# GpSimd's scale and shift of the normed rows start once all transposed tiles are out of PSUM

**Trace summary.** The page is one execution under the profiler, slowest core; times in us unless marked ns, Lnnn a source line. Parts: engine busy times, 40 slices in busy tenths (PEclk is TensorE's granted clock), DMA queues, the critical chain, the costliest instruction groups (busy, mean ns, idle before and its releaser), DMA issues. The chain is left out here.

```text
span 2194.1 us, 26300 instructions
## 1 busy us (share of the span) xinstructions
PE 1955.5 (89%) x10170; PEld 1279.7 (58%) x10170; DVE 574.5 (26%) x1003; ACT 453.2 (21%) x726; POOL 127.1 (6%) x141
## 2 busy tenths in 40 slices
PE   6999999999997869993799989999889999899882
PEld 5877778777785738882354454554545545445440
DVE  4223336835551763336100000000000000000006
ACT  3223332233331541123011100101101101011013
POOL 0000001000000100006000000000000000000001
PEclk9999999999998979996799999999999999999995
DMA  6332233433321823225599999999999999999975
GB/s 207 115 125 105 105 120 121 142 115 134 117 88 64 337 83 133 96 77 229 224 404 419 426 419 419 419 420 425 421 419 419 419 419 427 419 419 419 419 302 231
DMA packets 161274, 593.62 MB, mean 271 GB/s; under 512 B 17126, under 2 KB 54674, under 8 KB 108050
## 3 DMA queue, kind: packets, MB, share of 16 engines
q1 hardware_dynamic: 142422, 526.54, 60.3%
q0 software_dynamic: 12112, 46.70, 5.6%
q10 hardware_dynamic: 6704, 19.93, 2.3%
HBM read 544.33 MB, written 48.79 MB: 270 GB/s over the span
## 5 line engine op out<-in xcount | busy, mean ns | idle before, releaser
L1568 PE MATMUL mbank<-gu,xT 128*64 128x512 f32 x2048 | 466.2, 609 | 56.2 <-DMA gu<-in_w_up 55.5
L1568 PEld LDWEIGHTS mbank<-gu,xT 128*64 128x64 f32 x2048 | 146.6, 140 | 370.1 <-issue 270.9
L294 PE MATMUL bank<-xhi,whi 128*128 128x512 f32 x704 | 283.5, 403 | 1.0 <-ACT head L440 1.0
L294 PE MATMUL bank<-xlo,whi 128*128 128x512 f32 x704 | 276.1, 392 | 0.0
L294 PE MATMUL bank<-xhi,wlo 128*128 128x512 f32 x704 | 275.5, 391 | 0.0
L1679 PE MATMUL mbank<-gain,hT 128*128 128x128 f32 x2048 | 233.9, 275 | 0.0
L1679 PEld LDWEIGHTS mbank<-gain,hT 128*128 128x128 f32 x2048 | 231.2, 192 | 0.0
L1582 PE MATMUL mbank<-dn,hid_sb 128*64 128x512 f32 x1024 | 226.8, 595 | 0.0
L1808 DVE TENSOR_TENSOR act_sig<-mbank,act_sig 128x256 f32<-128x256 f32 x32 | 13.6, 425 | 775.8 <-ACT act_sig L1761 775.8
L510 DVE TENSOR_TENSOR wlo<-raw,whi 128x2048 fp32r<-128x2048 f32 x52 | 119.2, 2292 | 205.9 <-ACT whi L395 205.6
L294 PEld LDWEIGHTS bank<-xhi,whi 128*128 128x128 f32 x704 | 132.9, 189 | 40.3 <-issue 14.2
(11 more groups left out here) (311 smaller groups left out, 1757.8 us busy)
## 6 DMA issues: line engine op xcount, KB each, us to landing
dn<-in_w_down SPq DMA_DIRECT2D x64, 2048.0 KB, 13.0
gu<-in_w_gate SPq DMA_DIRECT2D x128, 1024.0 KB, 23.9
gu<-in_w_up SPq DMA_DIRECT2D x128, 1024.0 KB, 26.4
raw<-in_w_in SPq DMA_DIRECT2D x52, 1024.0 KB, 4.9
oraw<-in_w_out SPq DMA_DIRECT2D x16, 1024.0 KB, 5.0
gain<-in_ple_gate_w SPq DMA_DIRECT2D x16, 1024.0 KB, 21.0
scratch_yb<-gain ACTq DMA_DIRECT2D x64, 256.0 KB, 6.4
scratch_yb<-zeros SPq DMA_DIRECT2D x7, 1024.0 KB, 17.0
```

The lines of the kernel that those rows point to most:

```text
L294: last = pe.matmul(acc[t][:], b[:, kk, cut], a[:, kt, :], start=first, stop=final)
L1568: last = pe.matmul(hid[side * CAP:(side + 1) * CAP, :], xT[:, kt, :], gu[j][:, side, kk, :], start=(kt == 0), stop=(kt == DK - 1))
```

**Starting point.**

| what | value |
|---|---|
| time, median of 3 runs | 2200.21 us (2198.42 to 2200.36) |
| the profiled execution's own time | 2195.65 us |
| its span | 2194.1 us |
| PE, DVE, ACT, POOL busy | 89%, 26%, 21%, 6% of the span |
| GpSimd's scale, L1510 (x4) | 4514 ns each, first at 987.9 us |
| GpSimd's shift, L1512 (x4) | 4523 ns each, last start 1019.7 us |
| last product of the output projection | starts at 985.64 us |
| first product of the router, L1257 | starts at 1010.34 us |
| slot table written, L1492 | starts at 1052.10 us |
| first product of the experts, L1568 | starts at 1062.90 us |
| mean HBM read over the span | 270 GB/s, with writes |

**Reference program.**

```python
mix = hybrid_mixer(h, ...)                       # projections, SSD scan, sparse attention, output projection
h = layer_norm(ALPHA * h + mix, ln1_g, ln1_b)    # (h - mean) * rsqrt(var + eps) * g + b
ffn = grouped_moe(h, router_w, router_b, w_gate, w_up, w_down)
ple = jax.nn.sigmoid(h @ ple_gate_w) * (p @ ple_w)
h = layer_norm(ALPHA * h + ffn + ple, ln2_g, ln2_b)

def grouped_moe(h, ...):                         # 32 experts in 8 groups, top group, then top 2 experts in it
    affinity = jax.nn.sigmoid(hf @ router_w)
    ...                                          # group scores, argmax, top 2, ranks, destinations
    yb = lax.map(run, (xb, block_expert))        # silu(x Wg[e]) * (x Wu[e]) @ Wd[e], rows gathered by token
```

**Modification.** Before, GpSimd starts on row tile `t` when TensorE has transposed that tile. Now it waits, ahead of every tile, until both engines that empty PSUM have taken out all their units (`UNITS_H // 2` is 8 for each), which is the same condition under which TensorE starts the router's products. The instructions and their order on GpSimd stay the same.

```diff
                 for t in range(TT):
 
-                    pool.wait_ge(h_turned, (t + 1) * (DK // 4))
+                    for n in range(2):
+                        pool.wait_ge(h_out[n], UNITS_H // 2)
                     pool.tensor_tensor(h[:, t, :], h[:, t, :], gain[:, 0, :], ALU.mult).then_inc(gained, 1)
                     pool.wait_ge(gained, t + 1)
                     pool.tensor_tensor(h[:, t, :], h[:, t, :], gain[:, 1, :], ALU.add).then_inc(h_ready[t], 1)
```

**Effect.** Run time went up by 0.62%.

The changed kernel takes 2212.39 us, median of four runs (2209.1 to 2214.03), against 2199.32 us (2194.06 to 2200.36) for the kernel before in the same session: a ratio of 1.0062, 95% interval 1.0042 to 1.0083. It is slower by some 13 us.

A forecast was written before the change was run, and what follows sets the result against it. Bound by one chain from statistics through transposes, router and VectorE's routing to the experts, with GpSimd holding VectorE up. 3.7 us return in the transposes, but GpSimd's later end leaves routing 17.6 us later: 2217 us, from 2212 to 2221.

The forecast's parts named there:

- The hold itself: VectorE steps in transposes and routing last until a GpSimd instruction ends: 3.83, 3.11 and 4.54 us; 0.19 us once GpSimd is through.
- The gain in the transposes: Transposes: GpSimd leaves them, freeing the held one-column step's 3.7 us; `hT` complete at about 1006.5 instead of 1010.2.
- The router: Between `hT` and routing: no change of its own forecast; `hT` at about 1006.5, routing steps from about 1012.9.
- The end of GpSimd's work sets the routing: Routing: GpSimd runs 36.3 us, to 1042.8 instead of 1024.2; second `lo` done about 1043.0 against 1025.4, 17.6 us later.
- one held step per end of an instruction: Routing: one step passes at each of seven GpSimd instruction ends, the seventh being second `lo`; each further step worth 0.2 us.
- The rest of the kernel: After routing: unchanged, experts' loop at 421 GB/s, later start not made up; row stores end a few microseconds after 1043.
- The time: Whole kernel: 2217 us, from 2212 to 2221; chance of slower by over 0.2% 0.94.
- The way to the other side: Routing: VectorE not held by GpSimd; 3.7 us and 7.3 us return, 2189 us; chance of faster by over 0.2% 0.03.

**Why the prediction was right, and by what its sizes were off.**

Main cause, shown: a VectorE instruction with both inputs in SBUF is held while a GpSimd instruction that reads SBUF runs. GpSimd's eight instructions take 36.3 us in both kernels. Before, they ran from 987.87 to 1024.19 us, mostly beside the transposes, where little of VectorE's work has two SBUF inputs, and 7.6 us of them beside the routing, which started at 1016.58. With the change they run from 1002.85 to 1039.10 us, 28.6 us of them beside the routing, a chain that begins with such steps. The routing's first eight steps on 32 columns (from the start of the first `hi` to that of the second `gs`) grew from 9.11 to 28.71 us; with GpSimd's scale and shift left out it took 1.90 us, and the kernel 2184.5 us, against 2212.39 us with the change and 2196.69 us for the kernel before beside that run.

The Trainium skill, page "SBUF — State Buffer", section "Who interferes with whom", states that a VectorE instruction with two SBUF inputs contends with a GpSimd instruction that reads SBUF and not with one that only writes it. The runs agree: beside GpSimd's `tensor_tensor` instructions `hi` took up to 4.54 us, and 0.21 us beside memsets put in their place. The same section says that `copy`, `cast` and `tensor_scalar` can enter modes that use both ports, the one shared with GpSimd too, and then contend with it, if their operands meet certain conditions. In line with that, a `tensor_scalar` of 128x32 took 1.81 us and a cast of 128x8 took 1.65 us beside memsets, against 0.18 and 0.16 us, and the same `tensor_scalar` took 1.18 us beside GpSimd instructions of 512 columns that read SBUF; no trace shows the mode itself.

Point by point:

- The hold itself. I took it from one held step in the transposes and two in the routing of the kernel before, without saying which steps are held. It was right for the eight steps that mattered, which all have both inputs in SBUF. One row was misread on the way: the step of 0.19 us behind GpSimd's end was another one than those of 3.11 and 4.54 us; their like took 0.21 us, which changes nothing in the sum.
- The gain in the transposes. I said that the 3.7 us of one held one-column step come back. From the projection's last product to the router's first it is 4.35 us less. The difference is mostly the first such step, which had taken 0.53 us and now takes 0.16 us, and small ones. Right, slightly under-sized.
- The router. I took the way from the router's first product to the routing as unchanged. It grew by 1.39 us: the 32 products took 5.02 us instead of 3.64 us, at a granted clock of 0.72 instead of 1.00 (of 2.4 GHz). This cost nothing, since the routing steps behind wait for GpSimd's end in any case. It doesn't follow from GpSimd's later start: with that start and the same GpSimd work, but routing steps with an input in PSUM, the products took 3.64 us at 1.00, while the run with each GpSimd instruction cut into four had 5.02 us at 0.72 again. Why some traces have it stays open.
- The end of GpSimd's work sets the routing. I put it 57.2 us behind the last product's start; it was 56.6 us. The rule "one held step per end of an instruction" gave seven steps by then; it was eight, as at the end near 1034.5 two steps went through and not one. Each is worth 0.2 us, as said. Together the forecast of 17.6 us was 1.0 us too large against the 16.65 us of the traces.
- The rest of the kernel. I said that a later start of the experts isn't made up and that the stores of the rows end well before the routing. From `gs` to the token copy it is 27.20 us against 27.19 us, and the loop moves 421 GB/s as before; SyncE, whose last work there are the stores, was through at 1043.1 us, 23 us before the token copy. Right.
- The time. 2217 us was forecast, 2212.39 us measured. The sum itself, 17.6 us on the 2200.21 us of the kernel before, gives 2217.8 us, 5.4 us above the measured time: 0.9 us since the median of all runs of the kernel before was 2199.32 us, 1.0 us for the size above, and 3.6 us by which the medians differ less (13.1 us) than the traces (16.65 us). I take these 3.6 us for scatter in work that the change doesn't touch, which is argued and not shown: in the profiled pair the projection's last product came 3.15 us earlier after the change. The interval of the ratio, 1.0042 to 1.0083, is 9 to 18 us and holds the 16.65 us of the traces. What makes the same program reach that product between 981.35 and 987.59 us was not looked into.
- The way to the other side, that VectorE isn't held in the routing, would have needed steps of 0.2 us beside GpSimd. In these runs it exists for steps with an input in PSUM, and for reductions, which read one tensor (0.29 us beside GpSimd). With an input of each step in PSUM as far as the slot numbers, and GpSimd's work unchanged, the kernel took 2200.81 us, and of the steps left with two SBUF inputs the first six took 13.81 us.

The other runs bear the size out. The stretch from the projection's last product to the copy of the first expert's tokens, against 67.24 us in the kernel before, comes within 1.5 us of the measured difference in the four experiments, and within 3.6 us for the change itself:

| what was changed in the changed kernel | stretch, us | against before | measured against before |
|---|---|---|---|
| nothing | 83.89 | +16.65 | +13.1 |
| GpSimd's instructions in quarters | 76.69 | +9.45 | +10.9 |
| routing steps with an input in PSUM | 70.05 | +2.81 | +4.1 |
| memsets in place of GpSimd's rows | 62.61 | -4.63 | -4.7 |
| GpSimd's rows left out | 55.83 | -11.41 | -12.2 |

**What to carry to other kernels.**

Elementwise work on GpSimd is not free beside VectorE: place it where VectorE's instructions read PSUM, not beside a chain of small two-input steps in SBUF. One SBUF input is no safe side: the reductions ran on, but a `tensor_scalar` of 32 columns was held too (1.18 us beside GpSimd instructions of 512 columns). A chain of short steps suffers most, since nearly every one of them is held for a whole GpSimd instruction and those behind it wait as well; what it loses is the time to the end of GpSimd's work. Where GpSimd's result is needed at the end of a block, its own end can also set the time: with memsets in the place of the rows, the store behind the last memset held the block back. Look for a hold in durations, comparing one instruction's longest with its shortest, since the profile counts the hold as busy time and no wait names GpSimd.

**What the runs showed of the hardware that I had not expected.**

- In the changed kernel the two engines take turns, with a next instruction ready on both: one held VectorE step passes at six of the seven ends of a GpSimd instruction, and two at the other, near 1034.5, where GpSimd's next instruction took 4.55 us instead of 4.49 us.
- Even a step of one element on 32 partitions is held if both inputs are in SBUF: six of them took 13.81 us beside GpSimd instead of 1.05 us. A `tensor_scalar` of the same size, with one input, took 0.14 us beside the same GpSimd instruction.
- A memset on GpSimd, which reads nothing, doesn't hold two-input steps (0.21 us) but holds a `tensor_scalar` of 32 columns (1.81 us instead of 0.18) and casts (1.65 and 1.83 us instead of 0.16).
- Cutting GpSimd's `tensor_tensor` from 2048 to 512 columns raised four quarters' time from 4.5 to about 5.2 us (1.26 to 1.40 us each, plus gaps), and still shortened the stretch to the token copy by 7.2 us in the traces; the run times don't settle that gain.
